# LayerNorm statistics and the next group's RMSNorm apply, placed between the weight slabs' matmuls

## What was changed

The LayerNorm statistics become a list of five steps: one is issued after each of the slabs j = 1, 2 and 3, and what is left is issued after them. Their two sums use the PSUM banks 6 and 7 for both blocks, in place of four banks from the ring. The apply of the next group's RMSNorm becomes a list of eight pieces, one ahead of each down slab of the second half; both square roots are in the first piece.

```diff
--- before.py
+++ after.py
@@ -326,12 +326,18 @@
                                 reads=[b_ones, b_sq[s]], writes=[b_ps[pb]])
             stats_finish(pb, n0, n1, bi_, rt, b_rt)
 
-        def stats_finish(pb, n0, n1, bi_, rt, b_rt):
+        def stats_sqrt(pb, n0, n1, bi_, rt, b_rt):
             N = n1 - n0
             S.op("act", lambda e: e.activation(rt[:, n0:n1], ps[:, pb, 0:N], AF.Sqrt, bias=epsb[:, 0:1], scale=1.0 / D),
                  reads=[b_ps[pb], b_eps], writes=[b_rt[bi_]])
+
+        def stats_recip(n0, n1, bi_, rt, b_rt):
             S.op("dve", lambda e: e.reciprocal(rt[:, n0:n1], rt[:, n0:n1]),
                  reads=[b_rt[bi_]], writes=[b_rt[bi_]])
+
+        def stats_finish(pb, n0, n1, bi_, rt, b_rt):
+            stats_sqrt(pb, n0, n1, bi_, rt, b_rt)
+            stats_recip(n0, n1, bi_, rt, b_rt)
 
         def stat_sq(g, dc):
             xt_, bx = xv(g)
@@ -353,10 +359,10 @@
             n0, n1 = GROUPS[g][3][bi_]
             stats_finish(6 + bi_, n0, n1, bi_, rt, b_rt)
 
-        def apply_h(g, bi_, gcol):
+        def apply_h(g, bi_, gcol, dcs=range(8)):
             xt_, bx = xv(g)
             n0, n1 = GROUPS[g][3][bi_]
-            for dc in range(8):
+            for dc in dcs:
                 S.op("dve", lambda e, dc=dc: e.scalar_tensor_tensor(
                     hT[:, dc, n0:n1], xt_[:, dc, n0:n1], pc(gcol + dc), bcr[:, n0:n1], ALU.mult, ALU.mult),
                     reads=[bx[dc][bi_], b_par, b_bcr[bi_]], writes=[b_h[dc][bi_]])
@@ -501,29 +507,46 @@
                     pending.pop(0)()
                 pending.append(lambda j=j: (conv_b_prompt(j), conv_b_sample(j) if Tsm else None))
 
-            def ln_part1():
-                for bi_, (n0, n1) in enumerate(blocks):
+            def ln_steps():
+                p1, p2 = 6, 7
+
+                def sqs(bi_, js):
+                    n0, n1 = blocks[bi_]
                     N = n1 - n0
-                    p1 = psum()
-                    p2 = psum()
-                    for j in range(4):
-                        s = j % 2
+                    for j in js:
+                        S.op("act", lambda e, j=j, s=j % 2: e.activation(sq[:, s, 0:N], cbT[:, j, n0:n1], AF.Square),
+                             reads=[b_y[4 + j][bi_]], writes=[b_sq[j % 2]])
+
+                def mms(bi_, js):
+                    n0, n1 = blocks[bi_]
+                    N = n1 - n0
+                    for j in js:
                         S.mm_group_part(ps[:, p1, 0:N], ones[:, :], cbT[:, j, n0:n1], first=(j == 0), last=(j == 3),
                                         reads=[b_ones, b_y[4 + j][bi_]], writes=[b_ps[p1]])
-                        S.op("act", lambda e, j=j, s=s, n0=n0, n1=n1, N=N: e.activation(sq[:, s, 0:N], cbT[:, j, n0:n1], AF.Square),
-                             reads=[b_y[4 + j][bi_]], writes=[b_sq[s]])
-                        S.mm_group_part(ps[:, p2, 0:N], ones[:, :], sq[:, s, 0:N], first=(j == 0), last=(j == 3),
-                                        reads=[b_ones, b_sq[s]], writes=[b_ps[p2]])
-                    S.op("act", lambda e, p1=p1, n0=n0, n1=n1, N=N: e.activation(bcm[:, n0:n1], ps[:, p1, 0:N], AF.Copy, scale=1.0 / GW),
+                        S.mm_group_part(ps[:, p2, 0:N], ones[:, :], sq[:, j % 2, 0:N], first=(j == 0), last=(j == 3),
+                                        reads=[b_ones, b_sq[j % 2]], writes=[b_ps[p2]])
+
+                def fin(bi_):
+                    n0, n1 = blocks[bi_]
+                    N = n1 - n0
+                    S.op("act", lambda e: e.activation(bcm[:, n0:n1], ps[:, p1, 0:N], AF.Copy, scale=1.0 / GW),
                          reads=[b_ps[p1]], writes=[b_bcm[bi_]])
-                    S.op("dve", lambda e, n0=n0, n1=n1, N=N: e.tensor_tensor(tmp[:, 2, 0:N], bcm[:, n0:n1], bcm[:, n0:n1], ALU.mult),
+                    S.op("dve", lambda e: e.tensor_tensor(tmp[:, 2, 0:N], bcm[:, n0:n1], bcm[:, n0:n1], ALU.mult),
                          reads=[b_bcm[bi_]], writes=[b_tmp[2]])
-                    S.op("dve", lambda e, p2=p2, N=N: e.scalar_tensor_tensor(tmp[:, 2, 0:N], ps[:, p2, 0:N], 1.0 / GW, tmp[:, 2, 0:N], ALU.mult, ALU.subtract),
+                    S.op("dve", lambda e: e.scalar_tensor_tensor(tmp[:, 2, 0:N], ps[:, p2, 0:N], 1.0 / GW, tmp[:, 2, 0:N], ALU.mult, ALU.subtract),
                          reads=[b_ps[p2], b_tmp[2]], writes=[b_tmp[2]])
-                    S.op("act", lambda e, n0=n0, n1=n1, N=N: e.activation(bcr[:, n0:n1], tmp[:, 2, 0:N], AF.Sqrt, bias=epsb[:, 0:1], scale=1.0),
+                    S.op("act", lambda e: e.activation(bcr[:, n0:n1], tmp[:, 2, 0:N], AF.Sqrt, bias=epsb[:, 0:1], scale=1.0),
                          reads=[b_tmp[2], b_eps], writes=[b_bcr[bi_]])
-                    S.op("dve", lambda e, n0=n0, n1=n1: e.reciprocal(bcr[:, n0:n1], bcr[:, n0:n1]),
+                    S.op("dve", lambda e: e.reciprocal(bcr[:, n0:n1], bcr[:, n0:n1]),
                          reads=[b_bcr[bi_]], writes=[b_bcr[bi_]])
+
+                return [
+                    lambda: sqs(0, (0, 1)),
+                    lambda: (mms(0, (0, 1)), sqs(0, (2, 3))),
+                    lambda: (mms(0, (2, 3)), fin(0), sqs(1, (0, 1))),
+                    lambda: (mms(1, (0, 1)), sqs(1, (2, 3))),
+                    lambda: (mms(1, (2, 3)), fin(1)),
+                ]
 
             def ln_part2():
                 for bi_, (n0, n1) in enumerate(blocks):
@@ -579,9 +602,13 @@
                 if pending:
                     pending.pop(0)()
                 if j == 1:
-                    ln_part1()
+                    lnq = ln_steps()
+                if j >= 1:
+                    lnq.pop(0)()
             while pending:
                 pending.pop(0)()
+            while lnq:
+                lnq.pop(0)()
             ln_part2()
             for jj in range(2):
                 slot = next_slab()
@@ -637,12 +664,18 @@
                              reads=[b_ps[pg]], writes=[b_tmp[ts_]])
                         S.op("dve", lambda e, pu=pu, ts_=ts_, c=c, n0=n0, n1=n1, N=N: e.tensor_tensor(yfT[:, c, n0:n1], ps[:, pu, 0:N], tmp[:, ts_, 0:N], ALU.mult),
                              reads=[b_ps[pu], b_tmp[ts_]], writes=[b_y[c][bi_]])
+                n1q = []
                 if hf == 1 and not last_group:
-                    for bi_ in range(len(GROUPS[g + 1][3])):
-                        stat_fin(g + 1, bi_, bcr, b_bcr)
-                        apply_h(g + 1, bi_, P_GMIX)
+                    nb = GROUPS[g + 1][3]
+                    n1q = [lambda: (stats_sqrt(6, nb[0][0], nb[0][1], 0, bcr, b_bcr), stats_sqrt(7, nb[1][0], nb[1][1], 1, bcr, b_bcr),
+                                    stats_recip(nb[0][0], nb[0][1], 0, bcr, b_bcr))]
+                    n1q += [lambda d0=d0: apply_h(g + 1, 0, P_GMIX, range(d0, d0 + 2)) for d0 in range(0, 8, 2)]
+                    n1q += [lambda: (stats_recip(nb[1][0], nb[1][1], 1, bcr, b_bcr), apply_h(g + 1, 1, P_GMIX, range(0, 3))),
+                            lambda: apply_h(g + 1, 1, P_GMIX, range(3, 6)), lambda: apply_h(g + 1, 1, P_GMIX, range(6, 8))]
                 pend = None
                 for dc in range(8):
+                    if n1q:
+                        n1q.pop(0)()
                     slot = next_slab()
                     for (bi_, n0, n1, pb) in proj(slot, 0, 11, yfT, b_y, blocks, mw=1):
                         N = n1 - n0
```

## The computation

```python
def layer(x, ...):
    h = rmsnorm(x, g_mix)
    b_gate, c_gate, v, glu_val, glu_gate = split(h @ w_in, 5)     # 512 columns each
    y_a = b_gate * causal_dwconv(c_gate * v, conv_a_w)            # width 3
    conv_b = causal_dwconv(glu_val * sigmoid(glu_gate), conv_b_w) # width 31
    y_b = silu(layernorm(conv_b + conv_b_bias))                   # over 512 channels, per token
    x = x + concat(y_a, y_b) @ w_out
    h2 = rmsnorm(x, g_ffn)
    f = silu(h2 @ w_gate) * (h2 @ w_up)                           # 2816 columns
    return x + f @ w_down
# then a final rmsnorm
```

## Baseline

| what | value |
|---|---|
| time before, median of 2 | 1131.59 us (1131.48 to 1131.71) |
| profiled execution, its own time | 1125.42 us |
| its span, slowest core (core 7) | 1123.8 us |
| TensorE busy | 998.5 us, 89% of the span |
| VectorE, ScalarE busy | 415.5 us (37%), 231.3 us (21%) |
| TensorE's share of the chain that ended last | 81% (VectorE 10%) |
| TensorE waits for ScalarE squares of the LayerNorm (L513) | 18.3 us, 6 times |
| for ScalarE squares of the RMSNorms (L342) | 17.8 us, 8 times |
| for VectorE's gate products (L592) | 16.6 us, 3 times |

### Profiler output for the unedited kernel

How to read it: one execution, slowest core, us unless ns; L and a number is a source line. 1 busy time by engine, 2 the same in 40 slices (tenths; PEclk the granted TensorE clock), 3 DMA queues, 4 the chain that set the end, 5 groups by cost and what they waited for, 6 DMA issues and landing times.

```text
span 1123.8 us, 16424 instructions; the slowest of 8 cores (1083.0 to 1123.8 us)
## 1 busy us (share of the span) xinstructions
PE 998.5 (89%) x5448; PEld 893.8 (80%) x5448; DVE 415.5 (37%) x811; ACT 231.3 (21%) x445; POOL 102.4 (9%) x196
## 2 busy tenths in 40 slices
PE   3999886999999799998869999989997779999990
PEld 1888675888888688877748888868996769999990
DVE  3202655212211631036463321152787553322224
ACT  3112332111032121123221102212213321101120
POOL 1010000000100010100000011001010000011102
PEclk9999777788999888887779999999998767889995
DMA  9954333354654375542336786544982637767642
GB/s 275 310 188 150 113 113 113 113 167 128 212 187 153 103 232 169 150 141 85 118 108 203 236 264 213 176 150 136 291 264 77 206 113 214 228 199 239 192 129 94
DMA packets 42239, 195.26 MB, mean 174 GB/s; under 512 B 5232, under 2 KB 14192, under 8 KB 25008
## 3 DMA queue, kind: packets, MB, share of 16 engines
q0 software_dynamic: 26432, 174.34, 49.0%
q1 hardware_dynamic: 15728, 19.88, 5.7%
HBM read 183.65 MB, written 10.55 MB: 173 GB/s over the span
## 4 chain that ended last, share of the span: by engine, by line
PE 81%; DVE 10%; issue 3%; ACT 2%; DMA 2%; DVEq 0%; ACTq 0%; POOL 0%; SPq 0%; POOLq 0%
PE ps L121 66%; PE ps L408 15%; DVE hT L360 3%; DVE bcr L333 3%; DVE tmp L533 1%; DVE yfT L565 1%; DMA ypT<-ost 1%; DMA X<-xpT 1%; DMA ypT<-tmp 1%; DVE tmp L535 1%; ACT sq L342 0%; ACT yfT L537 0%; ACT L537 0%; DVE yfT L562 0%; ACT bcr L331 0%
## 5 line engine op out<-in xcount | busy, mean ns | idle before, releaser
L121 PE MATMUL ps<-hT,wsl 128*128 128x512 f32 (+1 forms) x3024 | 553.2, 348 | 22.5 <-DVE yfT L592 16.6
L121 PEld LDWEIGHTS ps<-hT,wsl 128*128 128x128 f32 x3024 | 501.1, 207 | 72.1 <-issue 24.7
L121 PE MATMUL ps<-yfT,wsl 128*128 128x256 f32 (+2 forms) x1440 | 263.7, 345 | 1.0 <-PE ps L121 0.8
L121 PEld LDWEIGHTS ps<-yfT,wsl 128*128 128x128 f32 x1440 | 237.7, 205 | 24.6 <-issue 1.8
L638 DVE TENSOR_TENSOR yfT<-ps,tmp 128x256 fp32r<-128x256 f32 (+2 forms) x132 | 69.2, 534 | 233.2 <-PE ps L121 228.5
L636 ACT ACTIVATE tmp<-ps 128x256 f32<-128x256 f32 (+2 forms) x132 | 62.5, 474 | 344.0 <-PE ps L121 310.7
L408 PE MATMUL ps<-ubp,diag 128*128 128x512 f32 (+1 forms) x744 | 124.6, 330 | 0.0
L408 PEld LDWEIGHTS ps<-ubp,diag 128*128 128x128 f32 x744 | 112.0, 200 | 10.6
L141 POOL DMA_DIRECT2D wsl<-w x108 | 57.9, 536 | 634.1 <-PE ps L121 387.0
L342 ACT ACTIVATE sq<-X 128x256 fp32r<-128x256 f32 (+2 forms) x128 | 59.1, 500 | 216.6 <-PE ps L408 147.5
L408 PE MATMUL ps<-sq,ones 128*128 128x256 f32 (+2 forms) x168 | 54.2, 394 | 51.6 <-ACT sq L513 18.3
(11 more groups left out here) (54 smaller groups left out, 298.6 us busy)
## 6 DMA issues: line engine op xcount, KB each, us to landing
wsl<-w POOLq DMA_DIRECT2D x108, 1024.0 KB, 6.2
wsl<-wd POOLq DMA_DIRECT2D x48, 704.0 KB, 4.6
diag<-dgw POOLq DMA_DIRECT2D x24, 1024.0 KB, 6.9
X<-xpT SPq DMA_DIRECT2D x4, 1024.0 KB, 21.0
ypT<-ost SPq DMA_DIRECT2D x16, 256.0 KB, 5.7
X<-xpT SPq DMA_DIRECT2D x4, 512.0 KB, 22.3
ypT<-ost SPq DMA_DIRECT2D x16, 128.0 KB, 3.8
X<-xpT SPq DMA_DIRECT2D x2, 768.0 KB, 9.0
```

The source lines that it names most:

```text
L121: ins = e.matmul(out_ap, l, r, start=(i == 0), stop=(i == n - 1))
```

## Expected

TensorE was taken to set the end, busy 89% of the span with 81% of the chain. The sum was 1131.6 - 12.5 (spread apply) + 7 (LayerNorm steps) = 1126 us, 8 in 10 between 1112 and 1138.

## On the chip

Faster: a run takes 2.2% less time than it did.

The change makes the kernel faster: 1110.55 us (median of 11 runs, 1103.4 to 1159.05) against 1131.59 us (median of 10, 1122.28 to 1167.74), ratio 0.978 with a 95% interval of 0.967 to 0.989, so whether it is faster by more than 2% stays open.

What follows compares the result with a forecast made beforehand.

Steps and rivals of the forecast that it cites:

- The term for the spread apply: Second down-projection's first slabs, at two group changes: TensorE's waits of 7.77 and 5.7 us go, less one for leftovers; 12.5 us off.
- The term for the LayerNorm steps: LayerNorm statistics: TensorE arrives 8 us earlier, VectorE's 10.3 us stand before the normalization; 2.3 us later per group, 7 us over three.
- That this part would give back what it takes: LayerNorm statistics moved between and behind projections: expected to give back more than it takes, about 2.3 us later per group.
- The side risk: TensorE's granted clock falls as gaps close, late statistics cost 5 us a group: 1140 us; slower by over 2%, chance 0.05.

## Afterwards

### Why the prediction was wrong

**The main cause of the gain** is the spread apply. Before, VectorE ran two reciprocals and sixteen products of the next group's RMSNorm in one piece of some 14 us; the residual add of the first down-projection chunk stood behind it, the square behind the add, and TensorE, which sums the squares between slabs, waited 7.8 us in one group and 5.9 us in the next. Spread over eight slabs, the piece delays no add. On one core at nearly the same clock (0.936 and 0.943) the eight slabs fell from 44.5 to 34.2 us and from 42.5 to 34.2 us: 18.5 of the 19.9 us that this core won. With that part alone they also took 34.2 us, and the kernel 1101.04 us against 1131.51; with the piece left whole but issued four slabs later, the wait came back there (7.5 and 5.7 us) and the slabs took 43.7 and 42.4 us.

**The forecast of 1126 us, no difference over 2%.** It was wrong. The kernel takes 1110.55 us in place of 1131.59, below the range of 1112 to 1138 us, and the ratio, 0.978 (0.967 to 0.989), shows a clear gain, though not that it passes 2%. Two terms of the sum failed. In both, a wait of TensorE was priced at its length, and the lower clock behind it was put at nothing.

**The term for the spread apply, 12.5 us taken off: right in mechanism, too small by 6 us.** I added the two waits, 7.8 and 5.7 us, and took one away for leftovers. The two waits went whole, and a wait costs more than its length: on core 1, in the 6.5 us behind it the granted clock was 0.62, where it had been 1.00 ahead of it, and the next slab took 5.93 us in place of 4.01. With the sums ahead of it that is 2.3 us behind the first wait and 2.2 behind the second. When the wait was filled with 36 useless matmuls (28 in the second group), that slab took 4.04 us at a granted clock of 1.00, and the eight slabs took 42.7 and 40.8 us: with more work, 1.8 and 1.7 us less. While TensorE stood still the granted clock fell to 0.50; it was still 0.50 when the next slab began, and 1.00 before that slab ended. The Trainium skill, "TensorE: Matmul & The Clock Gate", section "Part 1: The HAM clock gate", says that the slow clock of 1.2 GHz is the default and that activity lifts it to 2.4 GHz. The trace agrees: 0.50 at the end of the wait, 1.00 once TensorE had worked again. The slow slab behind the wait was in the trace before as well; I read the slowest core, whose clock was lower in other stretches too (0.81 from 426 to 438 us), and took 4.7 us for a slab that needs 4.2 us at full clock.

**The term for the LayerNorm steps, 7 us added: the wrong sign.** I had said that TensorE would come to the end of the four slabs 8 us earlier (10 us of statistics less 2 us of matmuls that stay), that 10.3 us of VectorE's statistics would then stand right ahead of the normalization, and that each group would lose 2.3 us. The 10.3 us were right: on the slowest core VectorE's statistics ran from 126.27 to 136.57 us, and the normalization, which started at 136.49 us, stood directly behind them. The 8 us were not, for two reasons. Only four sums stay, two of the values and two of their squares, 0.93 us, so the statistics give 9.0 us. Against VectorE's 10.2 us that alone would have been a loss of 1.2 us per group. The rest is the clock: before, the slab behind the wait for squares (5.35 us) started at a granted clock of 0.50, and on core 1 it took 1.3 us longer in group 0 and 1.9 us longer in group 1 than at 1.00. Now the wait stands behind the last slab, and what follows it there is done before VectorE is: TensorE still waits 5.2 us for the gate products. So core 1 won 10.3 and 11.0 us and gave back 10.2: 0.1 us in group 0 (its stage is 0.6 us shorter, but 0.5 of that was there ahead of the slab j = 1, where both kernels do the same) and 0.75 us in group 1. With the LayerNorm steps alone, groups 1 and 2 won 0.8 and 0.6 us, and the kernel showed no difference (ratio 0.996, 0.982 to 1.009).

**That this part would give back what it takes** was right as a mechanism, but for its size. Its wait for ScalarE's squares is not removed: TensorE waits 6.0 us for them in group 0, now behind the last slab, since the second block's squares still stand behind the first block's square root. In all these waits are 19.5 us, 18.3 us before.

**The sum with the terms as measured** is -18.5 us for the apply and -1.6 to -2.1 us for the LayerNorm, some 20 us, or 1111 us. That meets the measured median, though the terms come from a core whose clock is otherwise full and the median from slower cores. The interval of the ratio allows 13 to 37 us, so whether anything beyond these two adds to it, such as how often the slowest core's clock is held low, stays open.

**The side risk, a granted clock that falls as gaps close,** did not show on core 1: its mean was 0.936 before and 0.943 after. For the cores that set the time it stays open: the lowest mean of a core in a run was 0.807 to 0.896 after the change and 0.823 to 0.913 in seven runs of the kernel before.

### What to carry to other kernels

When one engine's piece of work stands in front of something that the busiest engine needs every few microseconds, cut it so that each part fits between two of those needs; moving it whole only moves the wait. Count a wait of TensorE at its length plus what the clock costs behind it, here 1.3 to 2.3 us on waits of 5 to 8 us, and read that from a core whose clock is otherwise full. Where a part is moved behind the last slab, compare how much earlier that point is reached with what now stands behind it: here 10.3 to 11.0 against 10.2 us, a gain too small to see in the time, and one that is there only because the slabs no longer run behind a wait.

### What was not expected of the hardware

Filling a wait of 7.8 us with 8.6 us of useless matmuls made the stretch of eight slabs 1.8 us shorter (42.7 against 44.5 us), though the kernel's time, from one run each, doesn't show it (1100.90 against 1100.61 us). The same matmuls, each made to wait for the one before, did the opposite: 0.62 us apart in place of 0.23, they let the granted clock fall to 0.52 although TensorE counts as busy for 15.8 of those 19.0 us, and the stretch grew to 63 us.
